# A hybrid decoder layer on eight cores: the order of the first blocks of the mixer is changed

### Which function is being tuned?

```python
def _s5_mixer(u, h0_re, h0_im, a_re, a_im, log_dt, b_re, b_im, c_re, c_im, d_skip, w_glu):
    ...
    dt_a = jnp.exp(log_dt.astype(f32))[:, None] * a
    a_bar = jnp.exp(dt_a)
    b_bar = ((a_bar - 1.0) / a)[:, :, None] * b
    bu = jnp.einsum('gph,nlgh->nlgp', b_bar, uf.astype(jnp.complex64))
    _, h = lax.associative_scan(_lin_rec_op, (a_seq, bu), axis=1)
    ...
    y = jnp.real(jnp.einsum('ghp,nlgp->nlgh', c, h)) + d_skip.astype(f32).reshape(S5_GROUPS, S5_CH) * uf
    y = jax.nn.gelu(y.reshape(n, l, D_S5), approximate=False)
    y = y * jax.nn.sigmoid(y @ w_glu.astype(f32))
    ...

def _layer(...):
    h = _rmsnorm(x, norm_mix_g)
    proj = h @ w_in
    u, v = proj[..., :D_S5], proj[..., D_S5:]
    y_s5, new_re, new_im = _s5_mixer(u, ...)
    y_pool, new_pool = _pool_mixer(v, ...)      # trailing means of 2, 4, 8, 16 rows, minus the row; per-group map
    x = x + jnp.concatenate([y_s5, y_pool], axis=-1) @ w_out
    h = _rmsnorm(x, norm_ffn_g)
    y_ffn, new_conv = _conv_ffn(h, ...)         # up-projection, causal conv of width 3, gelu(gate) * val, down-projection
    x = x + y_ffn
    ...
```

### What does the change do?

- GpSimd makes the angle table `tred` behind the first four inverse norms, and only when VectorE has written `G0` (semaphore `s_g0`). ScalarE's sines of it stand four squares later.
- `KB` is finished on VectorE ahead of the first block's pooling sums.
- The block 1 inputs get a place of their own, `u8b`, over `hM`. Their load waits for `KB` and no more for `within_chunks(0)`; the loads of blocks 2 and 3 wait for what last read `u8`. `gated(0)`, which writes `hM`, now waits for `within_chunks(1)`.
- The even half of `T8m` is copied by ScalarE, the odd half by GpSimd. On TensorE all eight tiles of the in-projection of block 1 stand ahead of `within_chunks(0)`.
- `from_states(2)` stands behind tiles 0 and 1 of the out-projection of block 1 instead of ahead of them.

```diff
@@ -198,6 +198,7 @@
     cos9 = sb("cos9", [128, NE, NQ], F32, o_ + 1088); o_ += 4096
 
     hM = sb("hM", [128, 8, BT], BF16, o_)
+    u8b = sb("u8b", [128, 8, 4, CH], BF16, o_)
     Dk = sb("Dk", [128, 512], F32, o_)
     Dkh = sb("Dkh", [128, 512], BF16, o_ + 2048)
     Dkl = sb("Dkl", [128, 512], F32, o_ + 3072)
@@ -273,6 +274,8 @@
 
     SAMP2 = 12
     t2 = lambda b, t: 4 * b + t + (1 if b == last else 0)
+
+    u8t = lambda b: u8b if b == 1 else u8
 
 
     X1SLOT = (0, 1, 2, 3, 0, 1, 2, 3, 4, 5, 6, 7, 0, 1, 2, 3, 0)
@@ -401,9 +404,11 @@
 
         def u_in(b):
             e.wait_ge(s_um, 128 * (b + 1))
-            if b > 0:
-                e.wait_ge(s_y1, b)
-            e.dma_start(out=u8[:].rearrange("p x k c -> p (x k c)"), in_=um_d[b]).then_inc(s_u8, 16)
+            if b == 1:
+                e.wait_ge(s_kd, 1)
+            if b > 1:
+                e.wait_ge(s_y1, 1 if b == 2 else 3)
+            e.dma_start(out=u8t(b)[:].rearrange("p x k c -> p (x k c)"), in_=um_d[b]).then_inc(s_u8, 16)
 
 
         def y_out(b):
@@ -583,7 +588,7 @@
                 for ri in range(2):
                     for a in range(2):
                         c0 = q4 * 512 + (kc * 2 + ri) * CH
-                        ins = e.matmul(PS[64 * a:64 * a + 64, c0:c0 + CH], lhsT=B8[:, q, ri, a, :], rhs=u8[:, 2 * q4 + a, kc, :],
+                        ins = e.matmul(PS[64 * a:64 * a + 64, c0:c0 + CH], lhsT=B8[:, q, ri, a, :], rhs=u8t(b)[:, 2 * q4 + a, kc, :],
                                        start=True, stop=True, tile_position=(0, 64 * a))
             ins.then_inc(s_l0)
 
@@ -593,13 +598,15 @@
         def within_chunks(b):
             e.wait_ge(s_in, b + 1)
             if b == 0:
-                e.wait_ge(s_t8m, 1)
+                e.wait_ge(s_t8a, 1)
                 e.wait_ge(s_h8, 1)
             for a in range(2):
+                if b == 0 and a == 1:
+                    e.wait_ge(s_t8m, 1)
                 for q in range(NQ):
                     x, kc = 2 * (q // 4) + a, q % 4
-                    e.matmul(y8(a, q), lhsT=T8m[:, 2 * q + a, :, :], rhs=u8[:, x, kc, :], start=(q % 8 == 0), stop=False)
-                    ins = e.matmul(y8(a, q), lhsT=H8[:, x, kc, :], rhs=u8[:, x, kc, :], start=False, stop=False)
+                    e.matmul(y8(a, q), lhsT=T8m[:, 2 * q + a, :, :], rhs=u8t(b)[:, x, kc, :], start=(q % 8 == 0), stop=False)
+                    ins = e.matmul(y8(a, q), lhsT=H8[:, x, kc, :], rhs=u8t(b)[:, x, kc, :], start=False, stop=False)
             ins.then_inc(s_y1)
 
         def from_states(b):
@@ -687,9 +694,8 @@
         chunk_states(0)
         norm1_tr(1, 2)
         norm1_tr(1, 3)
-        in_proj(1, range(4))
+        in_proj(1, range(8))
         within_chunks(0)
-        in_proj(1, range(4, 8))
         norm1_tr(2, 0)
         norm1_tr(2, 1)
         from_states(0)
@@ -730,13 +736,15 @@
             if b + 2 <= last:
                 norm1_tr(b + 2, 0)
                 norm1_tr(b + 2, 1)
-            if b < last:
+            if b == 1:
                 from_states(b)
             out_proj(b - 1, 0)
             if b + 2 <= last:
                 norm1_tr(b + 2, 2)
                 norm1_tr(b + 2, 3)
             out_proj(b - 1, 1)
+            if b == 2:
+                from_states(b)
             out_proj(b - 1, 2)
             if b == 1:
 
@@ -952,11 +960,6 @@
             evac_tr1(0, t)
         for k in range(4, 8):
             cast_w_in(k)
-        e.wait_ge(s_ptab, 6)
-        e.activation(out=tabsv[:], in_=tred[:], func=AF.Abs).then_inc(s_tav)
-        e.activation(out=tabs[:], in_=tred[:], func=AF.Sin).then_inc(s_sin)
-        e.wait_ge(s_tav, 1)
-        e.activation(out=tabc[:], in_=tabsv[:], func=AF.Sin, scale=-1.0, bias=V(V_HP)).then_inc(s_sin)
 
         e.wait_ge(s_zero, 2)
         for r, c in ((slice(0, 64), slice(0, 16)), (slice(64, 128), slice(16, 32))):
@@ -965,6 +968,11 @@
         ins.then_inc(s_cz)
         for n in range(4, 8):
             square1(n)
+        e.wait_ge(s_ptab, 6)
+        e.activation(out=tabsv[:], in_=tred[:], func=AF.Abs).then_inc(s_tav)
+        e.activation(out=tabs[:], in_=tred[:], func=AF.Sin).then_inc(s_sin)
+        e.wait_ge(s_tav, 1)
+        e.activation(out=tabc[:], in_=tabsv[:], func=AF.Sin, scale=-1.0, bias=V(V_HP)).then_inc(s_sin)
         evac_in(0, range(8))
         normed1(4)
         normed1(5)
@@ -983,9 +991,12 @@
         evac_tr1(1, 3)
         for n in range(8, 12):
             square1(n)
+        e.wait_ge(s_t8, 16 * T8)
+        e.activation(out=T8m[:, 0::2], in_=T8s[:, :, 0::2, :].rearrange("p j g h -> p g j h"), func=AF.Copy).then_inc(s_t8a)
+        evac_in(1, range(4))
         normed1(8)
         normed1(9)
-        evac_in(1, range(8))
+        evac_in(1, range(4, 8))
         evac_tr1(2, 0)
         normed1(10)
         evac_tr1(2, 1)
@@ -1167,7 +1178,7 @@
             TT(out=pg1[:], in0=bc(smv(WR), 16), in1=xa, op=ALU.mult).then_inc(o.up(s_v))
             TT(out=pg2[:], in0=bc(smv(WI_), 16), in1=ya, op=ALU.mult).then_inc(o.up(s_v))
             e.wait_ge(*o.last)
-            TT(out=G0[:, i], in0=pg1[:], in1=pg2[:], op=op).then_inc(o.up(s_v))
+            TT(out=G0[:, i], in0=pg1[:], in1=pg2[:], op=op).then_inc(o.up(s_g0))
             e.wait_ge(*o.last)
         pw = lambda a, n0: a[:, n0:n0 + T8, :].rearrange("p n q -> p q n").unsqueeze(3).broadcast_to([128, NQ, T8, 16])
         wb = lambda a: a.unsqueeze(2).broadcast_to([128, NQ, T8, 16])
@@ -1218,12 +1229,12 @@
         e.tensor_copy(out=PW[:, 0, :], in_=PR[:, 1, :])
         e.tensor_copy(out=PW[:, 1, :], in_=PI[:, 1, :]).then_inc(o.up(s_pw))
         e.wait_ge(s_zero, 5)
-        pool_sums(0)
 
         e.wait_ge(s_kmm, 1)
         e.wait_ge(s_dkl, 2)
         kb = rb2(("k",)).rearrange("p (a y) -> p a y", a=2)[96:128, :, 0:256].rearrange("p a (q h) -> p q a h", q=NQ)
         TT(out=KB[96:128], in0=kb, in1=Dkl[96:128, :].rearrange("p (q a h) -> p q a h", q=NQ, a=2), op=ALU.add).then_inc(o.up(s_kd))
+        pool_sums(0)
         e.wait_ge(s_v, o.n[s_v])
         pool_less(0)
 
@@ -1260,6 +1271,8 @@
 
 
         def gated(b):
+            if b == 0:
+                e.wait_ge(s_y1, 2)
             if b > 0:
                 e.wait_ge(s_op, 4 * b)
             for m in range(4):
@@ -1471,7 +1484,10 @@
 
         e.memset(uS8[:].rearrange("p a b c -> p (a b c)").bitcast(F32), 0.0).then_inc(s_zero)
         e.wait_ge(s_zero, 1)
-
+        inv1(0, 2)
+        inv1(2, 2)
+
+        e.wait_ge(s_g0, 2)
         t8 = sm[:, 11, :]
         e.wait_ge(s_lr, 1)
         e.tensor_scalar(out=t8, in0=sm[:, 2, :], scalar1=float(T8), scalar2=None, op0=ALU.mult).then_inc(s_ptab)
@@ -1487,8 +1503,6 @@
         e.wait_ge(s_ptab, 5)
         e.tensor_scalar(out=tred[:], in0=tred[:], scalar1=PI_LO, scalar2=-PI_LO, op0=ALU.min, op1=ALU.max).then_inc(s_ptab)
         e.wait_ge(s_ptab, 6)
-        inv1(0, 2)
-        inv1(2, 2)
 
         e.wait_ge(s_dk, 16)
         e.wait_ge(s_rs1, 4)
@@ -1519,9 +1533,10 @@
         e.dma_start(out=w_out[:, 0:4, :], in_=k3(w_out_d)[:, 0:4, :]).then_inc(s_wout, 16)
 
         e.wait_ge(s_t8, 16 * T8)
-        e.tensor_copy(out=T8m[:], in_=T8s[:].rearrange("p j g h -> p g j h")).then_inc(s_t8m)
+        e.tensor_copy(out=T8m[:, 1::2], in_=T8s[:, :, 1::2, :].rearrange("p j g h -> p g j h")).then_inc(s_t8m)
         halo(1)
         e.wait_ge(s_t8m, 1)
+        e.wait_ge(s_t8a, 1)
         e.wait_ge(s_u8, 32)
         e.dma_start(out=w_out[:, 4:8, :], in_=k3(w_out_d)[:, 4:8, :]).then_inc(s_wout, 16)
         inv1(SAMP1)
```

More of the change, by code:

```diff
@@ L248, in build_program @@
     s_ex, s_sin, s_wic, s_sq1, s_xn1, s_te1, s_iev, s_bst, s_kev = (sem(n) for n in ("ex", "sin", "wic", "sq1", "xn1", "te1", "iev", "bst", "kev"))
-    s_sq2, s_te2, s_pev, s_yg, s_th, s_cz, s_tav = (sem(n) for n in ("sq2", "te2", "pev", "yg", "th", "cz", "tav"))
+    s_sq2, s_te2, s_pev, s_yg, s_th, s_cz, s_tav, s_t8a = (sem(n) for n in ("sq2", "te2", "pev", "yg", "th", "cz", "tav", "t8a"))
     s_sie, s_syg, s_sth, s_sqs = sem("sie"), sem("syg"), sem("sth"), sem("sqs")
@@ L256, in build_program @@
     s_tap, s_cx, s_ax, s_xd2, s_yo = (sem(n) for n in ("tap", "cx", "ax", "xda", "yo"))
-    s_zero, s_rd, s_ra1, s_ra2, s_ra3, s_rs1, s_rs2, s_rs3, s_halo, s_prod, s_ptab, s_raS, s_rsS, s_dkl, s_t8m = (
-        sem(n) for n in ("zero", "rd", "ra1", "ra2", "ra3", "rs1", "rs2", "rs3", "halo", "prod", "ptab", "raS", "rsS", "dkl", "t8m"))
+    s_g0, s_zero, s_rd, s_ra1, s_ra2, s_ra3, s_rs1, s_rs2, s_rs3, s_halo, s_prod, s_ptab, s_raS, s_rsS, s_dkl, s_t8m = (
+        sem(n) for n in ("g0", "zero", "rd", "ra1", "ra2", "ra3", "rs1", "rs2", "rs3", "halo", "prod", "ptab", "raS", "rsS", "dkl", "t8m"))
     block = st.enter_context(nc.Block())
```

### What does the profiler show before the change?

One profiled execution on the slowest core, in us unless ns is written; L12 is line 12 of the kernel. 1 busy time (PEld: TensorE's weight loads), 2 busy tenths in 40 slices (PEclk: granted clock), 3 DMA queues, 4 the chain that ended last, 5 costly groups with the idle time before them and its releaser, 6 DMA issues.

```text
span 757.6 us, 12013 instructions; the slowest of 8 cores (749.7 to 757.6 us)
## 1 busy us (share of the span) xinstructions
PE 667.5 (88%) x4464; PEld 324.6 (43%) x4464; DVE 493.7 (65%) x462; ACT 322.6 (43%) x421; POOL 209.6 (28%) x203
## 2 busy tenths in 40 slices
PE   0377568996788898999999999999999999999995
PEld 0235335444343444444444444444444444444442
DVE  5999769796898565677677677677777632222222
ACT  3987295544434534444544544544544211111111
POOL 6552310110203122444344344344233110000000
PEclk9997889998999999999999999999999999999998
DMA  8956565492653520555335342122110643333210
GB/s 252 289 118 169 131 140 207 119 261 86 172 126 140 171 99 13 91 89 100 57 65 102 56 68 45 29 40 46 29 28 1 202 167 110 110 110 111 87 62 32
DMA packets 35241, 81.97 MB, mean 108 GB/s; under 512 B 4976, under 2 KB 15072, under 8 KB 35152
## 3 DMA queue, kind: packets, MB, share of 16 engines
q1 hardware_dynamic: 26592, 61.11, 24.9%
q0 software_dynamic: 8592, 20.09, 15.7%
HBM read 79.12 MB, written 22.96 MB: 135 GB/s over the span
## 4 chain that ended last, share of the span: by engine, by line
PE 79%; DVE 7%; issue 5%; POOL 4%; ACT 3%; DMA 2%; SPq 1%; DVEq 0%; ACTq 0%; POOLq 0%
PE ps L796 40%; PE ps L835 21%; PE ps L642 6%; PE ps L571 3%; PE ps L659 2%; PE ps L630 1%; DVE sb_x L1235 1%; DVE sb_hM L1267 1%; ACT sb_hT L867 1%; DMA sb_s5p<-s5p 1%; PE ps L614 1%; POOL sb_tred L1486 1%; POOL sb_stae L1460 1%; POOL sb_rstd L1462 1%; DMA sb_u<-um 1%
## 5 line engine op out<-in xcount | busy, mean ns | idle before, releaser
L796 PE MATMUL ps<-sb_h,sb_w_up 128*128 128x512 bf16 x1408 | 315.3, 379 | 3.4 <-DVE sb_cvt L1259 3.4
L1065 ACT ACTIVATE sb_cvt<-ps,sb_vecs 128x1024 f32<-128x1024 f32 (+1 forms) x88 | 106.1, 1205 | 166.8 <-PE ps L798 89.9
L796 PEld LDWEIGHTS ps<-sb_h,sb_w_up 128*128 128x128 bf16 x1408 | 112.7, 97 | 129.2 <-issue 4.8
L1257 DVE SCALAR_TENSOR_TENSOR sb_cvt<-ps,sb_vecs,sb_cvt 128x1023 f32<-128x1023 f32 (+1 forms) x88 | 112.8, 1282 | 83.8 <-ACT sb_cvt L1065 83.8
L1554 POOL TENSOR_TENSOR sb_actT<-sb_cvt 128x1024 bf16<-128x1024 f32 (+1 forms) x44 | 103.5, 2353 | 202.9 <-DVE sb_cvt L1259 185.9
L835 PE MATMUL ps<-sb_w_dn,sb_actT 128*128 128x512 bf16 x704 | 152.3, 379 | 0.0
L1259 DVE SCALAR_TENSOR_TENSOR sb_cvt<-ps,sb_vecs,sb_cvt 128x1022 f32<-128x1022 f32 x88 | 112.8, 1282 | 9.2
L835 PEld LDWEIGHTS ps<-sb_w_dn,sb_actT 128*128 128x128 bf16 x704 | 68.7, 98 | 83.2 <-issue 0.4
L1460 POOL TENSOR_SCALAR sb_stae<-sb_stat 128x1 f32<-128x1 f32 (+2 forms) x43 | 18.0, 419 | 291.2 <-ACT sb_yo L1100 142.9
L1100 ACT ACTIVATE sb_yo<-sb_xd 128x1024 f32<-128x1024 f32 (+1 forms) x17 | 18.0, 1057 | 129.9 <-DVE sb_xd L1446 129.9
L1446 DVE TENSOR_TENSOR sb_xd<-sb_xd,ps 128x1024 f32<-128x1024 f32 (+1 forms) x17 | 20.7, 1219 | 64.4 <-PE ps L835 64.4
(11 more groups left out here) (219 smaller groups left out, 611.8 us busy)
## 6 DMA issues: line engine op xcount, KB each, us to landing
sb_x<-x SPq DMA_DIRECT2D x22, 512.0 KB, 7.2
sb_w_up<-w_up POOLq DMA_DIRECT2D x22, 512.0 KB, 5.8
x<-sb_x SPq DMA_DIRECT2D x16, 512.0 KB, 3.0
sb_xd<-x SPq DMA_DIRECT2D x16, 512.0 KB, 3.9
y<-sb_yo SPq DMA_DIRECT2D x16, 512.0 KB, 2.9
sb_w_dn<-w_down POOLq DMA_DIRECT2D x22, 256.0 KB, 7.1
sb_stg<-w_in SPq DMA_DIRECT2D x8, 512.0 KB, 13.5
sb_x1b<-x SPq DMA_DIRECT2D x6, 512.0 KB, 7.8
```

The source lines that it names most:

```text
L796: ins = e.matmul(o[:, i * 512:(i + 1) * 512], lhsT=w, rhs=h2[2 * u + i][:, k, 0:512], start=(k == 0), stop=(k == 7))
L1065: e.activation(out=cvt[:, n % 2, gv, 0:1024 - c0], in_=bank(2 * pair(h), 2)[:, c0:1024], func=AF.Identity, scale=cw(ch, 2), bias=cb(ch)).t ...
L1257: STT(out=c1, in0=p1, scalar=cw(ch, 1), in1=c1, op0=ALU.mult, op1=ALU.add).then_inc(o.up(s_v))
```

### What were the times without the change?

| what | before |
|---|---|
| median of 3 runs | 758.76 us (758.18 to 776.93) |
| profiled execution: its own time, and the span of its slowest core | 758.65 us, 757.6 us |
| busy: TensorE, VectorE, ScalarE, GpSimd | 667.5, 493.7, 322.6, 209.6 us |
| 0 to 240 us: TensorE, VectorE, ScalarE, GpSimd busy | 163.86, 199.28, 135.07, 63.70 us |
| 90 to 110 us: VectorE busy | 4.41 + 4.86 us |
| granted TensorE clock at 80 to 90, 90 to 100, 100 to 110 us | 0.66, 1.00, 0.66 |

### Did it help?

The kernel now needs 1.1% less time.

| what | before | after |
|---|---|---|
| median | 758.76 us | 752.45 us (750.04 to 766.22, 5 runs) |
| ratio to the kernel before | 1 | 0.9893, 95% interval 0.9848 to 0.9938 |
| profiled execution: its own time, and the span of its slowest core | 758.65 us, 757.6 us (core 3) | 753.7 us, 752.7 us (core 7) |
| last states of block 2 to first rotation of block 3, slowest core | 26.5 us | 18.8 us |
| gating of block 0 begins, slowest core | 119.98 us | 119.96 us |

The change is faster by 1.1% by the ratio (0.6 to 1.5%) and by 6.3 us (0.8%) by the medians.

What follows compares the result with a forecast made beforehand. Up to about 240 us the order of the mixer's work, not TensorE's rate, sets the end, with VectorE the remaining limit; 758.8 - 9.5 (start, first block) + 1 (second) - 5 (third) = 745.3 us, range 739 to 753 us.

Steps and rivals of the forecast that it cites:

- the first block: Block 0's state outputs begin when its states are there (5.6 us), and the states come earlier: together 9.5 us gained.
- the third block: Two tiles of out-projection fill TensorE's 5.7 us wait for the states: 5 us gained.
- what is gained there arrives at the end: Up to about 240 us the mixer's order sets the end, so gains there reach it nearly whole.
- The start: Angle table behind G0 removes about 4 us of delays on ScalarE and VectorE; 2 us reach VectorE's first-block scan.
- the shorter copy of the table: First block: T8m copied in halves by two engines brings the states about 2 us earlier.
- The price of the shared place: Second block: its gating waits for the local kernel, whose inputs lie in hM: 1 us lost.
- The warning that was named: GpSimd makes the table only between VectorE's wide products; late sines hold up ScalarE's first in-projection evictions: 762 us.
- VectorE is the limit that remains: After the change VectorE limits the kernel, as it is nearly full from the second block on.

### Why was the prediction right in its direction and range, and wrong in its sum?

The forecast was 745 us, 13.8 us less than before, within 739 to 753 us. The measured 752.45 us lies just inside; the gain was 6.3 us, about half of the one that was summed. That it lies inside is luck: the first block gave nothing where 8.5 us net were summed, and the third block gave 7.8 us where 5 were. Had it given only its 5 us, the time would have been about 755 us, by an estimate from these numbers.

**Main cause of the gain: the third block's order.** The state outputs of block 2 used to stand ahead of the out-projection of block 1, and TensorE waited 5.7 us for the states with that work ready. With this part alone the kernel took 754.74 us (ratio 0.9924, 0.9882 to 0.9966), its profiled execution 750.20 us, against 753.7 us of the whole change; with this part alone taken back it stood at 1.0011 times the kernel before (0.9982 to 1.0041). In the mean of the eight cores the gating of block 0 begins 0.7 us later than before, the stretch from the last states of block 2 to the next rotation is 8.0 us shorter, and the whole span 7.7 us: what is gained there arrives at the end, as was said. The price was set at 5 us, the length of TensorE's wait. That term was too small: on the slowest core the stretch fell from 26.5 to 18.8 us, 7.8 us. What counts there is VectorE, which waited 6.4 and 2.2 us, 8.6 us in all, for the two tiles of out-projection, and now waits 1.0 us; and TensorE, which was busy for 2.0 of the 5 us between 180 and 185 us and at the lower of its two levels there (1.2 GHz, a granted clock of 0.50), is now busy throughout and stays at 2.4 GHz.

**The start: wrong.** It was said that the states of block 0 would be there 2 us earlier by the start. TensorE's first projection did begin early (ScalarE's first normalization at 19.7 instead of 24.2 us), but the table, moved behind G0, met VectorE's wide products: its operations took 3.90, 2.89, 5.48, 3.81 and 2.89 us on GpSimd instead of 1.90, 1.04, 3.65, 5.11 and 1.04. The next inverse norms came at 53 to 56 us, ScalarE waited 6.6 us for them ahead of the eviction of the input matrices, and TensorE 11.0 us for that eviction, which it left 2.2 us later than before (59.0 and 56.9 us). Another part of the change, which the prediction did not price, let this through to VectorE. The kernel's taps (`KB`) are now finished ahead of the first pooling sums, so VectorE stood 3.7 us for their product on all eight cores; before, the pooling sums filled the time from 58.1 to 62.4 us and it did not wait. The rotation of block 0 began at 69.9 instead of 66.3 us. By an estimate from these rows the sums in their old place would have covered that wait, as the product was there at 61.6 us; no run put them back alone, so how the delay divides between table and taps stays open. The Trainium skill, page "SBUF — State Buffer", section "SBUF: two separate sides", says that VectorE with two inputs in SBUF and a GpSimd operation that reads SBUF exclude each other for a whole instruction; the trace agrees in that both sides lengthen, four of the five operations above and most of VectorE's 2048-element products beside them, which took 2.7 to 4.3 us instead of 2.3. With the table in front again the first rotation began 2.8 us earlier in the mean of the cores (66.1 and 68.9 us), VectorE's wait for the taps was 0.4 to 1.6 us, and the kernel took 751.04 us.

**The first block: half right.** It was said that with the wait for the local kernel's table gone, the state outputs would begin when the states are there. They do: at 91.67 us, behind states written at 91.4 us. So 3.6 us were won there and not 9.5, as the states came 1.7 us later and not 4 us earlier. The 2 us for the shorter copy of the table did come: from the first rotation to the states 21.6 us instead of 23.4. ScalarE, less busy at that point, then came to its GELU 1.1 us behind the start of the state outputs instead of 3.7 us, and block 1's rotation began 6.4 us earlier (101.21 instead of 107.63).

**The price of the shared place: the step that failed.** The inputs of block 1 lie in `hM`, so the gating of block 0, which writes `hM`, waits for the local kernel of block 1. This was priced at 1 us. On TensorE that local kernel stands behind the gate projection, and this waits for the outputs to come back from HBM. They came late on half of the cores. On the slowest TensorE waited 4.8 us for them, took 6.47 us for the projection at a granted clock of 0.54, and VectorE, its scans ended at 113.5 us, stood 6.25 us. The gating began at 119.96 us, before at 119.98: all that the first block had won was lost again. Two runs show both halves of it. With the second half of the output weights (1 MB) loaded only behind the gate inputs, every core gated by 113.6 us and the kernel took 746.43 us (ratio 0.9838, 0.9823 to 0.9852). With the local kernel ahead of the gate projection VectorE's wait fell to 3.8 us on the slowest core, and the kernel took 749.74 us (0.9871, 0.9847 to 0.9895).

**A smaller loss.** Between 130 and 140 us the granted clock of the slowest core was 0.83 instead of 1.00, and TensorE's transposes and state outputs of block 1 took 1.87 and 1.82 us instead of 1.05 and 1.13. The out-projection behind them began 1.3 us later (134.5 and 133.2 us), and that is the 1.3 us by which block 2's rotation began later than before (160.5 and 159.2 us). Why the clock was lower there is not shown.

**The warning that was named.** The strongest way to the other side was that GpSimd gets through the table only between VectorE's products and the sines hold up the first evictions. The first half came true; the second did not: the sines were done at 45.0 us, and the first eviction began at 45.15 us, still 4.6 us earlier than before. The delay came through the inverse norms queued behind the table, and through the taps.

**"VectorE is the limit that remains."** Wrong between 113 and 120 us, where it stood idle, and the slowest cores were slow for that.

### What carries over to other kernels?

Where a buffer is given a second place over another one, the new wait is priced by what stands ahead of the releasing work on its engine, transfers too, and not by that work's own length. A gain early in a chain is worth nothing until the next wait for something else has been checked to move with it: here the round trip through HBM, which got slower as it moved into a 1 MB load. Work that is moved ahead is to be checked for what it will wait for in its new place. A wait of TensorE with ready work behind it is worth the wait that it causes on the next engine.

### What was not expected of the hardware?

- A 1 MB weight load by GpSimd's queue (10.7 us to landing) held up 8 writes of 64 KB by SyncE's queue, issued from 3 us behind it: from the last write's issue to that of the load that reads them back 5.9 us (core 7), against 1.8 us with the weights out of the way. The Trainium skill, page "DMA: Bandwidth & Descriptors", section "Queues, rings and completion order", says that each DMA engine takes turns between its queues packet by packet; the trace agrees in so far as both went on at once: the load was under way from 91.5 to 102.2 us, and the writes were issued between 94.8 and 100.6 us.
- The same kernel has cores of two kinds in one execution, 112.4 to 113.3 and 119.1 to 120.1 us at the gating, with rotations that began within 1.7 us of each other. Gate inputs that were asked for 3 us later made the gating 7 us later, through TensorE's wait, the lower clock of its projection and the local kernel that stood behind it.
- A VectorE operation on 272 elements took 1.88 us beside GpSimd's table and 0.30 us without it; with the table in front again it took 1.87 us.
